# Final pass of a mixture-of-experts step: four of nine tiles summed by TensorE, and VectorE's lower sums ordered behind the last scatter

## The edit

TensorE forms the sums of tiles 2, 4, 6 and 8 in PSUM: x1 times the identity, the lower rows times a diagonal matrix of their weights, and the upper rows times another. ScalarE builds the eight diagonal matrices after its last copy, and for these tiles ScalarE's square and VectorE's scaling read PSUM. VectorE keeps both sums of tiles 0, 1, 3, 5 and 7; its lower sums wait until GpSimd has issued the last scatter. The upper rows get nine buffers instead of four, so that all their loads are issued together, in four groups of one semaphore each. PSUM's banks are declared in pairs.

```diff
+SUM_PE = [2, 4, 6, 8]
+YY_GROUPS = [(0, 1), (2, 3), (4, 5), (6, 7, 8)]
...
-        yy = [s6y.take(f"yy{b}", [P, D], F32) for b in range(4)]
+        yy = [s6y.take(f"yy{i}", [P, D], F32) for i in range(T)]
...
+        sums = dict(zip(SUM_PE, (psOG, psT2, psS, psZ2)))
...
             sp.wait_ge(o_done, 1)
-            for i in range(4):
-                load_y(i, yy[i], 1, s_yy[i])
-
-            for i in range(T + 1):
-                if i + 4 < T:
-                    sp.wait_ge(s_ysum, i + 2)
-                    load_y(i + 4, yy[i % 4], 1, s_yy[i % 4])
-                if i > 0:
-                    t, n = final_tile(i - 1)
-                    sp.wait_ge(s_fo, i)
-                    sp.dma_start(rows(y_rows, t, n), x1(t)[0:n]).then_inc(s_out, 16)
+            for i in range(T):
+                load_y(i, yy[i], 1, s_yy[yy_group(i)])
+
+            for i in range(T):
+                t, n = final_tile(i)
+                sp.wait_ge(s_fo, i + 1)
+                sp.dma_start(rows(y_rows, t, n), x1(t)[0:n]).then_inc(s_out, 16)
...
+            def add_rows(j, lhsT, rhs, start, stop):
+
+                for h in range(2):
+                    d = slice(512 * h, 512 * (h + 1))
+                    last = nc.tensor.matmul(sums[j][:, d], lhsT, rhs[:, d], start=start, stop=stop, skip_group_check=True)
+                return last
+
+            pe.wait_ge(s_ya, NE)
+            pe.wait_ge(s_ylo, 16 * T)
+            for n, j in enumerate(SUM_PE):
+                add_rows(j, ident, x1(final_tile(j)[0]), True, False)
+                pe.wait_ge(s_dg, 1)
+                add_rows(j, dg[:, 0, n, :], y_lo[j], False, False)
+            for n, j in enumerate(SUM_PE):
+                pe.wait_ge(s_yy[yy_group(j)], 16 * len(YY_GROUPS[yy_group(j)]))
+                add_rows(j, dg[:, 1, n, :], yy[j], False, True).then_inc(s_fs, 1)
...
+            act.wait_ge(s_rv, 7)
+            for k in range(2):
+                for n, j in enumerate(SUM_PE):
+                    t = final_tile(j)[0]
+                    last = nc.scalar.activation(dg[:, k, n, :], ident, ACT.Copy, scale=w_of[:, k, t:t + 1])
+            last.then_inc(s_dg, 1)
...
             def sq_final(i):
                 t, n = final_tile(i)
-                act.wait_ge(s_ysum, i + 2)
-                nc.scalar.activation(junk3[0:n], x1(t)[0:n], ACT.Square, scale=D ** -0.5, accum_out=fst[0:n, i, 0:1])\
+                if i in SUM_PE:
+                    act.wait_ge(s_fs, sums_to(i))
+                    rows_ = sums[i]
+                else:
+                    act.wait_ge(s_ysum, i + 2 - sums_to(i))
+                    rows_ = x1(t)
+                nc.scalar.activation(junk3[0:n], rows_[0:n], ACT.Square, scale=D ** -0.5, accum_out=fst[0:n, i, 0:1])\
...
             dve.wait_ge(s_ylo, 16 * T)
+            dve.wait_ge(s_last, 1)
             for i in range(T):
-                last = add_lower(i, w_of[:, 0])
+                if i not in SUM_PE:
+                    last = add_lower(i, w_of[:, 0])
...
+                rows_ = sums[i] if i in SUM_PE else x1(t)
+                stt(out=x1(t)[0:n], in0=rows_[0:n], scalar=fst[0:n, i, 2:3], in1=fing[0:n], op0=ALU.mult,
                     op1=ALU.mult).then_inc(s_fo, 1)
 
             for i in range(T):
-                sum_rows(i)
+                if i not in SUM_PE:
+                    sum_rows(i)
                 if i > 1:
                     scale_rows(i - 2)
...
             for e in range(NE):
                 stage4(e)
+            pool.sem_inc(s_last, 1)
```

More of the change, by code:

```diff
@@ L127, in sem, with pair @@
             return ctx.enter_context(nc.semaphore(name))
-        psT = [bank("psT0"), bank("psT1")]
-        psZ = [bank("psZ0"), bank("psZ1")]
+        def pair(name):
+            both_ = bank(name, 2)
+            return both_, [both_[:, 0:512], both_[:, 512:1024]]
+        psT2, psT = pair("psT")
+        psZ2, psZ = pair("psZ")
         psS = bank("psS", 2)
-        psO = bank("psO")
-        psG = bank("psG")
+        psOG, (psO, psG) = pair("psOG")
         base = 16512
@@ L298, in build @@
         fst = s6.take("fst", [P, T, 4], F32)
-        s6y = Region(nc, base, 0, 57344)
-        yy = [s6y.take(f"yy{b}", [P, D], F32) for b in range(4)]
+        dg = s6.take("dg", [P, 2, len(SUM_PE), P], F32)
+        s6y = Region(nc, base, 0, 40960)
+        yy = [s6y.take(f"yy{i}", [P, D], F32) for i in range(T)]
         s6l = Region(nc, base, 90112, 114688)
@@ L338, in build @@
         s_wlo = sem("s_wlo")
-        s_zero = sem("s_zero")
         s_xsT = sem("s_xsT")
@@ L457, in build @@
         o_done = sem("o_done")
-        s_yy = [sem(f"s_yy{b}") for b in range(4)]
+        s_yy = [sem(f"s_yy{b}") for b in range(len(YY_GROUPS))]
+        s_last = sem("s_last")
+        s_dg = sem("s_dg")
+        s_fs = sem("s_fs")
         s_ysum = sem("s_ysum")
@@ L475, in build, with yy_group, sums_to @@
         wo_att = w_out[0:ATT].rearrange("(k c d) n -> k d c n", k=NKV, c=QPK)
+        sums = dict(zip(SUM_PE, (psOG, psT2, psS, psZ2)))
+        def yy_group(i):
+            return [i in g for g in YY_GROUPS].index(True)
+        def sums_to(i):
+            return len([j for j in SUM_PE if j <= i])
         def final_tile(i):
@@ L1284, in _ @@
                         down(wd[0], o_dn)
+                pe.wait_ge(s_ylo, 32 * T)
+            def add_rows(j, lhsT, rhs, start, stop):
[12 more added lines that the diff above has]
+                add_rows(j, dg[:, 1, n, :], yy[j], False, True).then_inc(s_fs, 1)
         @block.scalar
@@ L1661, in _ @@
             nc.vector.memset(logits[:, T_P, :], 0.0)
-            nc.vector.memset(small[:, 0:1], 1.0).then_inc(s_zero, 1)
-            dve.wait_ge(s_zero, 1)
+            step(nc.vector.memset(small[:, 0:1], 1.0))
             dve.wait_ge(s_gain, 32)
@@ L2245, in _ @@
             tt(w_of[:, 0, :], c9[8][:], lo[:], ALU.mult)
-            tt(w_of[:, 1, :], c9[8][:], hi[:], ALU.mult)
+            tt(w_of[:, 1, :], c9[8][:], hi[:], ALU.mult).then_inc(s_rv, 1)
             gate_up_lo(0, 0, 3)
@@ L2304, in _ @@
                 for i in range(T):
-                    last = add_lower(i, w_late)
+                    if i not in SUM_PE:
+                        last = add_lower(i, w_late)
                 link(last)
@@ L2308, in _ @@
             dve.wait_ge(s_ysum, 1)
-            dve.wait_ge(s_gain, 32)
+            dve.wait_ge(s_gain, 48)
             def sum_rows(i):
                 t, n = final_tile(i)
-                dve.wait_ge(s_yy[i % 4], (i // 4 + 1) * 16)
-                stt(out=x1(t)[0:n], in0=yy[i % 4][0:n], scalar=w_of[0:n, 1, t:t + 1], in1=x1(t)[0:n],
+                dve.wait_ge(s_yy[yy_group(i)], 16 * len(YY_GROUPS[yy_group(i)]))
+                stt(out=x1(t)[0:n], in0=yy[i][0:n], scalar=w_of[0:n, 1, t:t + 1], in1=x1(t)[0:n],
                     op0=ALU.mult, op1=ALU.add).then_inc(s_ysum, 1)
@@ L2322, in scale_rows @@
                 dve.wait_ge(s_fr, i + 1)
-                dve.wait_ge(s_ysum, i + 2)
-                stt(out=x1(t)[0:n], in0=x1(t)[0:n], scalar=fst[0:n, i, 2:3], in1=fing[0:n], op0=ALU.mult,
+                if i not in SUM_PE:
+                    dve.wait_ge(s_ysum, i + 2 - sums_to(i))
+                rows_ = sums[i] if i in SUM_PE else x1(t)
+                stt(out=x1(t)[0:n], in0=rows_[0:n], scalar=fst[0:n, i, 2:3], in1=fing[0:n], op0=ALU.mult,
                     op1=ALU.mult).then_inc(s_fo, 1)
             for i in range(T):
-                sum_rows(i)
+                if i not in SUM_PE:
+                    sum_rows(i)
                 if i > 1:
```

## The program it belongs to

```python
y = jnp.zeros((n, D_MODEL), jnp.float32)
for e in range(N_EXPERTS):
    hid = jax.nn.silu(t @ w_gate[e]) * (t @ w_up[e])
    y = y + combine[:, e:e + 1] * (hid @ w_down[e])      # combine: two nonzero weights per row
...
xp = xp + hier_moe(rmsnorm(xp, norm_ffn_g[l]), *moe_args)
...
y_prompt = rmsnorm(xp, final_norm_g)                     # the same for the sample rows
```

## Baseline

| what | value |
|---|---|
| time, median of 3 runs | 755.86 us (755.34 to 759.77) |
| profiled execution: its own time, its span | 757.19 us, 755.5 us |
| TensorE busy | 693.1 us (92%) |
| VectorE busy | 562.5 us (74%) |
| ScalarE busy | 449.3 us (59%) |
| GpSimd busy | 156.0 us (21%) |

### Profiler output for the unedited kernel

One profiled execution on the slowest core, in us unless ns is written; L12 is line 12 of the kernel. 1 busy time (PEld: TensorE's weight loads), 2 busy tenths in 40 slices (PEclk: granted clock), 3 DMA queues, 4 the chain that ended last, 5 costly groups with the idle time before them and its releaser, 6 DMA issues.

```text
span 755.5 us, 11932 instructions
## 1 busy us (share of the span) xinstructions
PE 693.1 (92%) x3855; PEld 554.7 (73%) x3855; DVE 562.5 (74%) x868; ACT 449.3 (59%) x696; POOL 156.0 (21%) x154
## 2 busy tenths in 40 slices
PE   7899999999999999999887999999999999999700
PEld 4677887787787678788686788888888888888500
DVE  4854855855858884444874999999999999999757
ACT  6544354454455652223232988888888888888423
POOL 1110010110110110000003233333333333331343
PEclk9999999999999999999999999999999999999955
DMA  9950710110111637205159799999999999996657
GB/s 351 337 183 29 167 56 1 56 56 0 56 56 63 227 139 303 89 29 190 62 205 372 306 372 385 387 388 369 401 390 391 372 400 380 385 386 231 226 192 287
DMA packets 50346, 175.11 MB, mean 232 GB/s; under 512 B 12016, under 2 KB 16056, under 8 KB 42120
## 3 DMA queue, kind: packets, MB, share of 16 engines
q1 hardware_dynamic: 40808, 157.12, 56.0%
q0 software_dynamic: 9216, 16.93, 6.0%
q10 hardware_dynamic: 288, 0.62, 0.3%
HBM read 155.91 MB, written 35.37 MB: 253 GB/s over the span
## 4 chain that ended last, share of the span: by engine, by line
PE 42%; DVE 3%; DMA 2%; issue 2%; POOL 1%; ACT 1%; POOLq 0%; SPq 0%; DVEq 0%
PE psZ L1187 24%; PE psS L1214 12%; PE psT L741 4%; PE psZ L982 2%; DMA xg<-h_d,idx_src 1%; PE psO L741 1%; DVE x1a L2317 1%; DVE x1a L2324 1%; DMA yy<-y_d 0%; POOL fst L2434 0%; DMA y_d<-y_t,idx_dst 0%; ACT junk L1644 0%; POOL y_d L2386 0%; PE psG L1047 0%; PE psZ L1137 0%
## 5 line engine op out<-in xcount | busy, mean ns | idle before, releaser
L2071 DVE TENSOR_TENSOR wg_lo<-wg,wg_hi 128x1024 fp32r<-128x1024 f32 x128 | 150.7, 1219 | 3.0 <-ACT wg_hi L1305 2.9
L1305 ACT ACTIVATE wg_hi<-wg 128x1024 fp32r<-128x1024 f32 x128 | 128.8, 1061 | 5.5 <-DVE small L2189 2.8
L1187 PE MATMUL psZ<-wg_hi,xg_hi 128*128 128x512 f32 x256 | 103.2, 403 | 0.6 <-ACT xg_hi L1305 0.6
L1187 PE MATMUL psZ<-wg_hi,xg_lo 128*128 128x512 f32 x256 | 101.2, 395 | 0.0
L1187 PE MATMUL psZ<-wg_lo,xg_hi 128*128 128x512 f32 x256 | 100.6, 393 | 0.0
L810 PE MATMUL psZ<-wi_hi,xT_hi 128*128 128x512 f32 (+1 forms) x256 | 97.1, 379 | 1.9 <-DVE wi_lo L1677 1.6
L2386 POOL DMA_INDIRECT y_d<-y_t,idx_dst x32 | 55.5, 1733 | 190.2 <-ACT y_t L1305 189.9
L810 PE MATMUL psZ<-wi_hi,xT_lo 128*128 128x512 f32 (+1 forms) x256 | 94.2, 368 | 0.0
L810 PE MATMUL psZ<-wi_lo,xT_hi 128*128 128x512 f32 (+1 forms) x256 | 94.2, 368 | 0.0
L2217 DVE TENSOR_TENSOR wd_lo<-wd,wd_hi 128x2048 fp32r<-128x2048 f32 x31 | 71.1, 2293 | 22.3 <-ACT wd_hi L1305 22.3
L2382 POOL DMA_INDIRECT xg<-h_d,idx_src x32 | 58.3, 1823 | 29.1 <-issue 15.8
(11 more groups left out here) (287 smaller groups left out, 1290.2 us busy)
## 6 DMA issues: line engine op xcount, KB each, us to landing
wg<-w_gate SPq DMA_DIRECT2D x32, 1024.0 KB, 9.4
wg<-w_up SPq DMA_DIRECT2D x32, 1024.0 KB, 14.1
wd<-w_down SPq DMA_DIRECT2D x32, 1024.0 KB, 9.3
y_d<-wo_stage SPq DMA_DIRECT2D x1, 4608.0 KB
mix_d<-mix_t SPq DMA_DIRECT2D x9, 512.0 KB, 2.7
m_t<-mix_d SPq DMA_DIRECT2D x9, 512.0 KB, 3.8
h_d<-h_t SPq DMA_DIRECT2D x9, 512.0 KB, 3.6
wi_raw<-w_in SPq DMA_DIRECT2D x4, 1024.0 KB, 14.7
```

Of the source, the lines that this page charges most:

```text
L1187: last = nc.tensor.matmul(psZ[z][:], a[:, c, :], w, start=(n == 0), stop=(n == 3 * DC - 1))
L1305: return nc.scalar.activation(out, in_, ACT.Copy)
L2071: tt(wg_lo[k][:, :, c, :], wg[k][:, :, c, :], wg_hi[p][:].bitcast(F32), ALU.subtract).then_inc(s_wgl, 1)
```

## Expected

The end was taken to hang on one chain: last scatter, upper-row loads, VectorE's final pass. 722.1 + 14 x 1.28 + 1.5 gave 741.5; with 4.3 for the last store and 1 allowed, 747 us, range 743.5 to 751.

## Measured

Faster: a run takes 0.96% less time than it did.

| | before | after |
|---|---|---|
| time, median | 756.93 us (755.34 to 759.77, 8 runs) | 750.80 us (749.87 to 752.82, 8 runs) |
| ratio, 95% interval | | 0.9904, 0.9881 to 0.9926 |
| profiled execution: its own time, its span | 757.19 us, 755.5 us | 750.12 us, 748.4 us |
| TensorE, VectorE, GpSimd busy | 693.1, 562.5, 156.0 us | 714.6, 553.0, 146.0 us |

A forecast was written before the change was run, and what follows sets the result against it.

The forecast's parts named there:

- The scatter: After the last expert: VectorE's lower sums hold up GpSimd's next-to-last scatter (9.67 us); without them the last lands 7.5 us earlier.
- What the wait gives: Lower sums ordered behind the last scatter: of 7.5 us, some 6 reach the start of VectorE's final pass, about 722.1.
- TensorE's work beside VectorE: Tail: TensorE's 24 matmuls at 0.45 us, or twice that, fit in beside VectorE; two thirds need no upper row.
- The final pass: VectorE's upper sums and scalings at the end: 14 operations of 1.28 us plus 1.5 us waiting, from 722.1 to 741.5.
- TensorE's clock: TensorE's matmuls in the tail: 0.45 us each, or twice that at the low clock of the page's last slices.
- the last store: End of the kernel, after VectorE's final pass: takes 4.3 us, as before.
- the allowance for queued loads and branches: Tail: 1 us for nine loads queued together ahead of the stores and for branches that stood in idle time before.

## Review

### Why the prediction came near, and which terms were wrong

The forecast was 747 us, range 743.5 to 751, with a chance of 0.72 for faster by over 1%. The time was 750.80 us: inside the range, close to its upper end. At 0.96% (0.74 to 1.19%) it came just short of that 1%, an outcome that had been given 0.24.

**The main cause of the gain, measured.** VectorE's work after the last expert fell from 27 operations to 19, since TensorE took over both sums of four tiles, and what remained no longer stood in the way of the last two scatters. Counted from one event in every trace (ScalarE's copy of the last-but-one expert's sums out of PSUM), the changed kernel's span ended 38.2 us later and that of the kernel before 45.4: 7.2 us less. With the kernel before and only the lower sums made to wait for the last scatter it was 43.2 (2.15 us less); with everything but that wait 40.6 to 40.8 (4.6 to 4.7 us less). So TensorE's sums with the loads' buffers carry about two thirds and the wait one third, and the two nearly add up. The share of the nine buffers by themselves was not tried; with four buffers VectorE had waited for upper rows only once within the pass, 0.86 us, so they could give little alone.

**The scatter: right.** The forecast took it that VectorE's lower sums held up the next-to-last scatter, 9.67 us long. With the wait added and nothing else it took 0.97 us; with five sums beside it, 6.31; and it ended about 0.86 us after the last sum each time. The forecast put the last scatter's landing at 717.7; the loads behind it were issued at 718.64. The Trainium skill (page "SBUF — State Buffer", section "Who interferes with whom") says that VectorE instructions with two inputs in SBUF contend with GpSimd instructions that read SBUF. The lower sums are of that form, and these durations agree, if the scatter, which takes its row numbers from a tile in SBUF, counts as such a reader; no run shows that by itself.

**What the wait gives: right in kind.** It was said that of some 7.5 us about 6 would reach the start of the final pass. The loads came 7.0 us earlier and the first upper sum 4.8 (12.63 against 17.42 us after the common event). Between the two, 2.2 us were lost: the first sum, of a tile with 8 rows, began 4.23 us after the first load's issue, against 2.04 us in the kernel before. The changed kernel makes it wait for the second tile's rows as well, by a shared semaphore; no run separated the two. With the wait alone the nine sums filled the time won, and only 2.15 us came out at the end.

**TensorE's work beside VectorE: this step failed.** The forecast read 0.45 us for a matmul from a row with eight records, and concluded that 24 of them, even at twice that, fit in beside VectorE's work. Those eight records came from four calls: an f32 matmul of 512 columns leaves two. A call of the sums took 0.86 us at full clock, and 24 take 20.6 us; in TensorE's order 18 of them come before the first tile is finished. TensorE worked from 714.33 to 736.34 with short gaps, its first tile was done at 730.67, and VectorE stood idle for 2.18 us until it could scale it. With 32 matmuls instead of 24 the wait became 8.3 us and the end came 6.25 us later; with 16 it was 0.4 us, and the pass took 20.28 instead of 21.29 us. VectorE's own order adds to this wait: TensorE began tile 4's upper product at 730.49, and the load semaphore for it covers tile 5 too, so VectorE's sum of tile 5, 1.27 us, could have stood in the gap, yet it is written behind the scaling and ran at 734.00. Another order was not tried. The Trainium skill (page "FP8 and Floating Point Precision", section "TensorE Precision Notes") says that true FP32 takes four passes through the array; 0.86 us against 0.23 us from one expert matmul of the same width with fp32r operands to the next is a ratio of 3.7, and agrees.

**The final pass: mis-sized.** It was to be 14 operations of 1.28 us and 1.5 us of waiting, 19.4 us from 722.1. It took 21.29 us from 722.87: back to back the operations come every 1.20 us, and the idle time was 4.1 us, of which TensorE's late tile made 2.2. When the wait on the scatter was taken out again, the pass began 3.8 to 4.3 us later but lasted only 19.5 to 20.1 us, since TensorE was then ready: a third to two fifths of what the earlier start brings is lost again in the pass.

**TensorE's clock.** The forecast left open whether it would run at the lower level. It did not: these two stretches of the final pass (columns as busy us and instructions of PE, PEld, DVE, ACT, POOL, then granted clock, DMA share, GB/s), the first of the kernel before, the second of the changed one, show 0.50 (1.2 GHz) after TensorE had been idle since 713.6, and 1.00 (2.4 GHz) where the sums keep it busy.

```profile
727.00:736.00 9.00, 0.00 (x0) 0.00 (x0) 7.12 (x6) 5.54 (x12) 3.89 (x3) 0.50 0.90 317
```

```profile
723.00:731.00 8.00, 8.00 (x20) 3.50 (x19) 6.10 (x5) 3.08 (x7) 2.70 (x2) 1.00 0.98 377
```

**A span taken for a time.** The sum, 741.5 plus 4.3 for the last store plus 1 us of allowance, is the end of a span, and was given as the time. Both profiled executions took 1.7 us more than their spans (757.19 and 755.5; 750.12 and 748.4). So of the 3.8 us by which 747 was short, 1.6 lie in the trace (746.8 against 748.4) and most of the rest in this. The last store itself took 4.24 us, as said. That the trace's part is no larger is partly luck: the last scaling ended at 744.16, 2.7 us after 741.5, and 1.9 of that came in the pass, beyond the waiting that had been counted; the allowance for queued loads and branches took up 1 us of it.

### What to carry to other kernels

Before work is moved to an idle engine, count its calls against the records of a row: here two records belonged to one f32 matmul, and work that seemed to fit in beside was the next limit. An indirect DMA issued by GpSimd that is much longer in one place than in others may be held by VectorE, as here: behind nine sums it took 9.67 us, behind five 6.31, and with the sums ordered after it 0.97. But a wait added to let it pass pays only as far as the delayed work still has room, so such a wait is best joined with a cut in that work.

### What the runs showed of the hardware

A scatter beside VectorE's sums did not slow down in proportion: it ended 0.85 to 0.86 us after the last one of a back-to-back series of five or nine, as if it had got no turn between them. Even with the wait an earlier scatter, from 705.61, took 1.47 us and ended 0.85 us after a two-input subtraction of VectorE (703.94 to 706.23). The Trainium skill (page "SBUF — State Buffer", section "Who interferes with whom") infers that this form does not stall descriptor generation; the row suggests that it does, though no run took that subtraction away.

GpSimd's power of one column shows the same. These are rows of the changed kernel's timeline:

```profile
736.38 1.28 DVE L2371 SCALAR_TENSOR_TENSOR x1a<-psT,fst,fing 128x1024 f32<-128x1024 f32 x1
...
736.86 0.55 POOL L2483 TENSOR_TENSOR fst<-fst,small 128x1 f32<-128x1 f32 x1 [1.18 <-ACT fst L1690]
737.58 1.27 DVE L2362 SCALAR_TENSOR_TENSOR x1a<-yy,w_of,x1a 128x1024 f32<-128x1024 f32 x1
...
738.18 1.07 POOL L2483 TENSOR_TENSOR fst<-fst,small 128x1 f32<-128x1 f32 x1 [0.78 <-ACT fst L1690]
```

Beside a scaling that reads PSUM the power took 0.55 us; beside a sum with both inputs in SBUF it took 1.07 and ended 0.40 us after that sum. In the kernel before it took 1.21 us in most of the pass. The short power here is that of a tile that VectorE sums, and the long one that of a tile that TensorE sums: what counts is the VectorE instruction beside it. Scaling from PSUM thus also shortens GpSimd's step for the tile whose power falls beside it; what that is worth by itself was not measured.
